# DeltaNet's triangular inverse: products of levels 1 to 4 in 32 by 32 tiles on the array's diagonal

## The edit

Levels 1 to 4 of U and levels 2 to 4 of X are products of matrices that are block diagonal in blocks of 32. Each 64 by 64 product is replaced by two of 32 by 32; four such tiles, one for each group of 32 partitions, lie on the array's diagonal. The off-diagonal 32 by 32 blocks, which are zero, aren't multiplied any more (in U they aren't written any more either). U has 32 matmuls instead of 16 at a level, with 32 streamed columns instead of 64; X has 64 instead of 32, with 16 streamed columns instead of 32. Levels 0 and 5 of U and 1 and 5 of X stay as they are.

```diff
+        QUARTERS = tuple((slice(32 * q, 32 * q + 32), 32 * (q % 2), 16 * (q % 2)) for q in range(4))
+
@@ U @@
-                for d, g, m, u, h in gunits():
-                    mm = nc.tensor.matmul(gbank(w, 0)[h, L * u:L * u + L], gunit(w, (G_LV0, G_LV1)[v % 2], u)[h],
-                                          ident[h, h] if v == 0 else gunit(w, G_X, u)[h], start=True, stop=True)
+                lv = (G_LV0, G_LV1)[v % 2]
+                if v in (0, 5):
+                    for d, g, m, u, h in gunits():
+                        mm = nc.tensor.matmul(gbank(w, 0)[h, L * u:L * u + L], gunit(w, lv, u)[h],
+                                              ident[h, h] if v == 0 else gunit(w, G_X, u)[h], start=True, stop=True)
+                else:
+                    for d, g, m, u in gpairs():
+                        for r, c, _ in QUARTERS:
+                            mm = nc.tensor.matmul(gbank(w, 0)[r, L * u + c:L * u + c + 32], gunit(w, lv, u)[r, c:c + 32],
+                                                  gunit(w, G_X, u)[r, c:c + 32], start=True, stop=True)
@@ X @@
+                    if 2 <= v <= 4:
+                        for r, c, c2 in QUARTERS:
+                            at = 32 * u + c2
+                            nc.tensor.matmul(blocks_of(gbank(w, 1)[r, at:at + 16], v), xt[r, c:c + 32],
+                                             alternate(us[r, c:c + 32], v, d), start=True, stop=True)
+                        for r, c, c2 in QUARTERS:
+                            at = 256 + 32 * u + c2
+                            mm = nc.tensor.matmul(blocks_of(gbank(w, 1)[r, at:at + 16], v), us[r, c:c + 32],
+                                                  alternate(xt[r, c:c + 32], v, 1 - d), start=True, stop=True)
+                        continue
```

## What the kernel has to compute

```python
L = GDN_CHUNK                                  # 64
kk = jnp.einsum('bhcid,bhcjd->bhcij', kf, kf)
a_mat = jnp.where(strict, bf[..., :, None] * dec * kk, 0.0)
eye = jnp.eye(L, dtype=f32)
t_inv = lax.linalg.triangular_solve(eye + a_mat, jnp.broadcast_to(eye, a_mat.shape),
                                    left_side=True, lower=True, unit_diagonal=True)
w_v = jnp.einsum('bhcij,bhcjv->bhciv', t_inv, bf[..., None] * vf)
w_k = jnp.einsum('bhcij,bhcjd->bhcid', t_inv, (bf * jnp.exp(gc))[..., None] * kf)
```

## Where the time went without the edit

| | |
|---|---|
| median of three runs | 2448.91 us (2445.56 to 2452.78) |
| profiled execution, span | 2445.5 us |
| PE busy | 2182.3 us (89%), 22734 matmul records |
| PEld (weight loads) busy | 1372.9 us (56%) |
| DVE busy | 1592.7 us (65%) |
| ACT busy | 1094.5 us (45%) |

### One profiled run, no edit

How to read it: one execution, slowest core, us unless ns; L and a number is a source line. 1 busy time by engine, 2 the same in 40 slices (tenths; PEclk the granted TensorE clock), 3 DMA queues, 4 the chain that set the end, 5 groups by cost and what they waited for, 6 DMA issues and landing times.

```text
span 2445.5 us, 52023 instructions
## 1 busy us (share of the span) xinstructions
PE 2182.3 (89%) x22734; PEld 1372.9 (56%) x22734; DVE 1592.7 (65%) x2501; ACT 1094.5 (45%) x1400; POOL 84.2 (3%) x94
## 2 busy tenths in 40 slices
PE   2999988777989999998999988887879999999894
PEld 1566678755545555554566678755554454444442
DVE  3656545577355454456746545586469999988796
ACT  3333412346142222213333422365347878877683
POOL 0000000000000000000000000000000111100001
PEclk7999979889989999999999979888869999999897
DMA  8210010052143435121211010010069999998895
GB/s 311 78 56 34 8 39 4 32 226 92 70 172 121 173 146 233 53 87 35 78 53 36 1 46 4 19 55 1 1 278 403 406 406 406 405 403 347 331 372 213
DMA packets 58290, 381.23 MB, mean 156 GB/s; under 512 B 7280, under 2 KB 8432, under 8 KB 16592
## 3 DMA queue, kind: packets, MB, share of 16 engines
q1 hardware_dynamic: 46704, 321.01, 33.4%
q0 software_dynamic: 11360, 56.89, 6.0%
HBM read 362.41 MB, written 15.47 MB: 155 GB/s over the span
## 4 chain that ended last, share of the span: by engine, by line
PE 76%; DVE 13%; ACT 5%; DVEq 2%; DMA 2%; issue 1%; SPq 1%; ACTq 0%; POOL 0%; PEldq 0%
PE ps L147 11%; PE ps L148 11%; PE ps L149 11%; PE ps L1983 7%; PE ps L1957 5%; PE ps L1959 5%; PE ps L1958 5%; PE ps L320 2%; PE ps L1259 2%; PE ps L1255 2%; PE ps L1243 1%; DVE att L1576 1%; PE ps L1512 1%; PE ps L1265 1%; DVE work L260 1%
## 5 line engine op out<-in xcount | busy, mean ns | idle before, releaser
L147 PE MATMUL ps<-scan,work 128*128 128x512 f16 (+1 forms) x1024 | 286.6, 304 | 40.1 <-DVE work L260 32.8
L148 PE MATMUL ps<-scan,work 128*128 128x512 f16 (+1 forms) x1024 | 287.7, 304 | 0.0
L149 PE MATMUL ps<-scan,work 128*128 128x512 f16 (+1 forms) x1024 | 284.3, 303 | 0.0
L1941 DVE SCALAR_TENSOR_TENSOR work<-ring,work 128x2048 f16<-128x2048 f32 x68 | 154.1, 2287 | 21.3 <-ACT work L1937 21.3
L1664 DVE SCALAR_TENSOR_TENSOR xT<-ps,mod,xT 128x128 f32<-128x128 f32 x208 | 102.3, 544 | 96.0 <-PE ps L149 96.0
L147 PEld LDWEIGHTS ps<-scan,work 128*128 128x128 f16 x1024 | 100.8, 98 | 112.3 <-issue 32.2
L147 PE MATMUL ps<-pj,scan 128*128 128x128 f16 (+1 forms) x544 | 152.2, 304 | 10.4 <-DVE pj L495 7.4
L1941 DVE SCALAR_TENSOR_TENSOR scan<-ring,scan 128x2048 f16<-128x2048 f32 x68 | 155.5, 2288 | 8.4 <-ACT scan L1937 8.4
L1941 DVE SCALAR_TENSOR_TENSOR pj<-hT,pj 128x2048 f16<-128x2048 f32 x68 | 152.5, 2284 | 6.3 <-ACT pj L1937 6.3
L148 PE MATMUL ps<-pj,scan 128*128 128x128 f16 (+1 forms) x544 | 154.9, 304 | 0.0
L260 DVE SCALAR_TENSOR_TENSOR work<-ring,work 128x2048 f16<-128x2048 f32 x52 | 118.5, 2288 | 55.8 <-ACT work L253 55.3
(11 more groups left out here) (416 smaller groups left out, 5081.4 us busy)
## 6 DMA issues: line engine op xcount, KB each, us to landing
ring<-in_e SPq DMA_DIRECT2D x136, 1024.0 KB, 8.4
hT<-in_e SPq DMA_DIRECT2D x68, 1024.0 KB, 8.0
ring<-in_d SPq DMA_DIRECT2D x33, 1024.0 KB, 6.5
ring<-in_wmod SPq DMA_DIRECT2D x24, 1024.0 KB, 9.3
ring<-in_win SPq DMA_DIRECT2D x24, 1024.0 KB, 4.9
pj<-in_wmod POOLq DMA_DIRECT2D x12, 1024.0 KB, 7.0
hT<-in_wmod POOLq DMA_DIRECT2D x12, 1024.0 KB, 15.9
yslots<-pj POOLq DMA_DIRECT2D x17, 512.0 KB, 8.6
```

The source lines that it names most:

```text
L147: nc.tensor.matmul(out, w[0], x[0], start=start, stop=False)
L148: nc.tensor.matmul(out, w[0], x[1], start=False, stop=False)
L149: return nc.tensor.matmul(out, w[1], x[0], start=False, stop=stop)
L1941: nc.vector.scalar_tensor_tensor(msplit(n)[1], mring(n), W_SCALE, msplit(n)[0], ALU.mult, ALU.subtract).then_inc(S["m_used"], 1)
```

## A guess before measuring

TensorE was taken to set the pace while the waves run; 640 records at 18.5 ns, 11.8 us per wave against 9.3, add 25 us over ten waves, about 21 showing, perhaps a few for tile-size changes: 2472 us, range 2422 to 2530.

## Measured

The kernel now needs 0.68% more time.

The changed kernel took 2464.8 us (median of four runs, 2462.54 to 2469.59), against 2448.2 us for the kernel before beside it: a ratio of 1.0068, 95% interval 1.0056 to 1.0081, so 16.6 us slower. Its profiled execution spans 2463.0 us.

A forecast was written before the change was run, and what follows sets the result against it.

The forecast's parts named there:

- the sum: Waves on TensorE: 640 records at about 18.5 ns, 11.8 us per wave against 9.3; 25 us more over ten waves.
- The pace of a small tile's record, put at 18.5 ns: Changed U and X steps: in-order records within a tile prevent full fourfold overlap; about 18.5 ns, below 22 ns shortest seen.
- Break-even at 14.6 ns per record: Changed U and X steps: 640 records per wave cost the former 9.3 us if spaced 14.6 ns apart.
- The weight columns, not the streamed ones, as what bounds an X step of 64 by 64 tiles: X and U steps before: 32 streamed columns cost what 64 do, 29 ns; 64 weight columns or a fixed record price sets it.
- The 361 ns of a router record with 128 weight columns: Eight streamed columns under 128 weight columns still take 361 ns a record, cited as speaking for the weights.
- Changes between tile sizes "may add a few": Between steps in the waves: changing tile size, priced by no row, may add a few us.
- The other side, 2424 us if the four tiles ran side by side at 10 ns a record: Waves: 6.4 us per wave, 29 us less over ten, about 25 on the path; faster by over 0.3% had chance 0.32.

## Afterwards

### Why the prediction held, and which step of it failed

The forecast was slower, 2472 us, from a sum in which the small tiles themselves cost more: 640 records per wave at about 18.5 ns each, against 320 at 29 ns. The time came out at 2464.8 us, slower by 16.6 us. The direction and the size held; the reason did not, and that the number came so near is luck: the tiles were faster than forecast, and a wait that the sum didn't have took more than they saved.

**Main cause.** The change makes TensorE wait for its own instructions. Instructions arrive in blocks of 256, and the closest spacing is about 3.5 us (3.47 at the least in the kernel before, 3.25 in the changed one). At 3.47 us that is 13.6 ns for an instruction and 27 ns for a record, which is two of them, a weight load and a matmul. The five waves of a layer hold, in the kernel before, 4,160 records, 8,320 instructions, 32.5 blocks: 113 us of supply in a stretch of 176 to 179 us. With the change it is 5,760 records, 45 blocks, 156 us of 187, and the small tiles use records in bursts, one in 9 ns. TensorE then runs dry: 35.1 us of waits that no semaphore ends, each ending 1.19 to 1.52 us after a block's packet, where there were none. With U alone in tiles (37.5 blocks per layer) the waits were 0.2 us and the kernel 0.38% faster than before; with X alone (40 blocks) 20.9 us and 0.11% slower; with both 35.1 us and 0.68% slower. With all tiles kept but one record for each product, so that instructions are as many as before, there was no such wait, and the kernel took 2426.91 us against 2449.08. With half of the tile products left out, again as many instructions as before, it was 0.6 us and 2430.92 us. Both of these also took work from the array; no run added instructions alone to the kernel before.

The Trainium skill, page "Runtime: NRT & Kernel Launch", section "Instruction fetch mechanics", says that instructions are refilled in 16 KiB blocks of 256 and that the fetch is hidden, because dispatch is slower than the refill. The blocks agree with this trace (6,400 instructions, 25 packets more); that the fetch is hidden does not, by 35.1 us.

**The pace of a small tile's record, put at 18.5 ns: mis-sized, and with the wrong sign for the step.** The argument was that two records of one tile follow each other in order, so four tiles can't overlap fourfold. The records follow each other far closer than that: where instructions were at hand, a tile U step had 0.56 us from its first to its last record start (63 spacings, 8.9 ns each), and a tile X step 1.08 us (127 spacings, 8.5 ns), at a granted clock of 1.0 (2.4 GHz). Before it was 0.93 and 1.81 us at that clock (medians). That is about 0.37 us less per U step and 0.73 per X step, 37 us less over 40 and 30 steps, and not the 25 us more of the sum.

The page "TensorE: Matmul & The Clock Gate" of the Trainium skill, section "Wait — 56ns, not 53.3ns?", puts the least spacing of matmul starts, one matmul right behind the other, at about 25 ns however few columns stream. With four tiles on the diagonal, a case that this section doesn't set apart, this trace has 8.5 to 8.9 ns.

**"Break-even at 14.6 ns per record" left out the supply.** The sum compared only what the array takes for 640 records a wave with what it took for 320 (9.3 us over 640 records is 14.5 ns). The kernel before ran its dense stretches at 29 ns per record, just above the 25 to 28 ns that blocks 3.25 to 3.56 us apart allow; nothing in its waits shows that, for TensorE never had to wait for them. Any saving there that is paid in instructions could show only as far as that supply allowed.

**Where the saving went.** In the two stretches of waves, one for each layer, the changed steps kept TensorE busy 31.0 us less (79.6 against 110.6 us, each moment counted once). Against that stand the 35.1 us of waits, and 23.1 us more in the steps that the change didn't touch (215.9 against 192.8 us). Shorter waits for VectorE and ScalarE, 51.4 us before and 42.4 after, gave back 9.0 us: -31.0, +23.1, +35.1 and -9.0 make 18.2 of the 18.6 us that the stretches grew; the rest are gaps too short for the view of waits.

The untouched steps ran at the lower clock level, 1.2 GHz, for 78 us of their busy time, against 42 before; a U step of 64 by 64 tiles takes 1.66 us there and 0.93 at 2.4 GHz, so an estimate from these numbers gives the clock some 16 of the 23.1 us. The clock fell 15 times in the two stretches, against 6 before, once at 386.9 us, right behind the wait of 1.56 us that ended at 386.62. That the waits for instructions brought the clock down is likely but not shown: the kernel with X alone in tiles had 20.9 us of them at a granted clock of 0.87 and 0.86.

**The weight columns, not the streamed ones, as what bounds an X step of 64 by 64 tiles:** borne out against the streamed columns, otherwise not settled. An X step before and a tile U step after both stream 32 columns; with 64 by 64 tiles its records start 29 ns apart, with 32 by 32 tiles 8.9. But the rows of a tile and the number of tiles at work, four instead of two, changed with the weight columns, and no run parted them. The 361 ns of a router record with 128 weight columns, taken as a sign for the weights, is how long one record lasts; those records start 214 ns apart. Likewise a record of 64 by 64 tiles lasts 219 ns, and the next starts after 29.

**Changes between tile sizes "may add a few":** no run shows a price. U alone in tiles has four steps per wave that stand between steps of the other size, and it was 8 us faster than the kernel before.

**The other side, 2424 us if the four tiles ran side by side at 10 ns a record:** that was right about the tiles, which took 8.5 to 8.9 ns a record, and the kernels whose instructions were not more than before came near to it, 2426.91 and 2430.92 us, though each of them also streams less through the tiles than the change does.

### What to carry to other kernels

Smaller tiles buy array time with instructions, so set both against each other: divide the instructions of the dense stretch by its length, and compare with the closest spacing of the instruction packets in the trace (here 256 in about 3.5 us). Apply the change where the stretch has room (here U, 0.38% faster) and leave it where it hasn't, or find the form that needs fewer records for a product. A wait of TensorE put down to "issue" in the middle of a step, soon after an instruction packet, is the sign to look for; it can stand at a step that the change didn't touch. Compare the granted clock as well: here it was lower with the waits, and untouched steps took longer.

### What the runs showed of the hardware that was not expected

Four 32 by 32 tiles on the diagonal take float32 records 8.5 to 8.9 ns apart, against 29 ns for two 64 by 64 tiles, so a product of twice the records is done in 0.6 of the time (1.08 against 1.81 us). The instruction queue fetches one block after the other: a packet of about 1.0 us, and in none of the six traces under 3.24 us from the start of one to the next, even where the tiles could use 256 instructions in 1.1 us (128 records 8.5 ns apart).
